# ScalarE instead of GpSimd separates the gathered rows of the next expert into 16-bit halves

### Which function is being tuned?

```python
g, idx = lax.top_k(jnp.swapaxes(aff, 1, 2), cap)          # cap = 258 tokens for each of 16 experts
xs = jax.vmap(lambda ub, ib: ub[ib])(u, flat_idx).reshape(B, N_EXPERTS, cap, D)
hid = jax.nn.silu(jnp.einsum('becd,edf->becf', xs, w_gate)) * jnp.einsum('becd,edf->becf', xs, w_up)
ys = jnp.einsum('becf,efd->becd', hid, w_down) * g[..., None]
out = zeros((T, D)).at[ib].add(ys)                        # D = 1024, F = 2048
```

### What was edited?

GpSimd's four copies into `planes` become four of ScalarE, one in each of the last four quarters of b = 3. The list is sent two quarters earlier, and VectorE reads it before quarter 1 of b = 3, not 4. The transposes are issued behind the last load of down rows (m = 23), which now waits for `planes`, and no longer behind the first load of the next expert. The joins lie at steps k = 4 to 12 of down, one or two small ones each, not at 5 to 12 in pairs; the two leftover tokens are rounded at k = 11, not 13, and their rest formed at k = 12, not 14. TensorE turns the leftover tokens after row 9, not 10.

```diff
+        JOIN_STEPS = {4: ((0, 0),), 5: ((0, 1),), 6: ((0, 2), (1, 0)), 7: ((1, 1),), 8: ((1, 2), (2, 0)),
+                      9: ((2, 1),), 10: ((2, 2), (3, 0)), 11: ((3, 1), (KD // 2, 2)), 12: ((3, 2),)}
+        REST_STEPS = {7: 0, 9: 1, 11: 2, 13: 3}
...
# SP
+                    if m == 23:
+                        sp.wait_ge(x_planed, 4 * n + 4)
+                    down_rows(n, m)
+                    if m == 23:
+                        for b in range(2):
+                            for h in range(2):
+                                sp.dma_start_transpose(x_cols[:, h, :, b * P:(b + 1) * P], planes[:, b, h, :])\
+                                  .then_inc(x_crossed, 16)
...
-                    if m == 0:
-                        sp.wait_ge(x_planed, 4 * n + 4)
                     gate_up_piece(n + 1, m)
-                    if m == 0:
-                        (the same four transposes)
...
# GpSimd
-                    pool.wait_ge(quarters, QE * n + c + 6)
+                    pool.wait_ge(quarters, QE * n + c + 4)
...
-                for b in range(2):
-                    pool.wait_ge(gathered[b], 16 * n + 32)
-                    pool.wait_ge(carrier_set, CARRIES * n + 3 + NT + b)
-                    carry_wait()
-                    for h in range(2):
-                        nc.gpsimd.tensor_copy(planes[:, b, h, :], x_halves[:, b, h]).then_inc(x_planed, 1)
...
# ScalarE
+            def part_x(n, b, h):
+                act.wait_ge(gathered[b], 16 * n + 32)
+                nc.scalar.activation(planes[:, b, h, :], x_halves[:, b, h], ACT.Copy).then_inc(x_planed, 1)
...
                 for q in range(8):
                     split_ahead(n, 8 * b + q + 3, with_finals)
+                    if parts and q >= 4:
+                        part_x(n, (q - 4) // 2, q % 2)
...
-                    gate_up(n, b)
+                    gate_up(n, b, parts=b == 3)
...
-                    if k == 13:
-                        round_x(KD // 2, XT + n + 1)
+                    for i, h in JOIN_STEPS.get(k, ()):
+                        if h < 2:
+                            join_x(n, i, h)
+                        elif i < KD // 2:
+                            round_joined(n, i)
+                        else:
+                            round_x(i, XT + n + 1)
...
# VectorE
-                    gate_up(n, b, list_at=4 if b == 3 else None)
+                    gate_up(n, b, list_at=1 if b == 3 else None)
...
-                    if k == 14:
-                        rest_of_x(KD // 2, XT * n + 2 * XT)
+                    if k in REST_STEPS:
+                        rest_of_joined(n, REST_STEPS[k])
+                    if k == 12:
+                        rest_of_x(KD // 2, XT * n + 2 * XT - 1)
...
# TensorE
-                    if k == 10:
+                    if k == 9:
                         turn_left(n)
```

More of the change, by code:

```diff
@@ L512, in encoder_kernel @@
                       (slice(768, 896), (4, 5, 6)), (slice(896, D), (7, 0, 1)))
-        CARRIES = NT + 7
+        CARRIES = NT + 5
         LEFT_STEPS = {20: 0, 21: 1, 22: 2, 23: 3, 24: 4, 25: 5, 26: 6, 28: 7, 29: 8, 30: 9,
@@ L651, in _ @@
                         gate_up_piece(n, m)
-                    else:
-                        down_rows(n, m)
+                        continue
+                    if m == 23:
[6 more added lines that the diff above has]
+                                  .then_inc(x_crossed, 16)
                 for m in range(SLOTS):
@@ L659, in _ @@
                         sp.wait_ge(left_done, 32 * n + 2 * k + 2)
-                    if m == 0:
-                        sp.wait_ge(x_planed, 4 * n + 4)
                     gate_up_piece(n + 1, m)
-                    if m == 0:
-                        for b in range(2):
-                            for h in range(2):
-                                sp.dma_start_transpose(x_cols[:, h, :, b * P:(b + 1) * P], planes[:, b, h, :])\
-                                  .then_inc(x_crossed, 16)
             for m in range(SLOTS, 24):
@@ L778, in _ @@
                 gather()
-                for b in range(2):
-                    pool.wait_ge(gathered[b], 16 * n + 32)
-                    pool.wait_ge(carrier_set, CARRIES * n + 3 + NT + b)
-                    carry_wait()
-                    for h in range(2):
-                        nc.gpsimd.tensor_copy(planes[:, b, h, :], x_halves[:, b, h]).then_inc(x_planed, 1)
                 pool.wait_ge(list_kept, 3 * n + 3)
                 pool.wait_ge(scattered, 48 * n)
-                pool.wait_ge(carrier_set, CARRIES * n + 5 + NT)
+                pool.wait_ge(carrier_set, CARRIES * n + 3 + NT)
                 carry_wait()
-                pool.wait_ge(carrier_set, CARRIES * n + 6 + NT)
+                pool.wait_ge(carrier_set, CARRIES * n + 4 + NT)
                 for j in range(2 * LEFT):
@@ L805, in _ @@
                 pool.wait_ge(quad_done, n + 1)
-                pool.wait_ge(carrier_set, CARRIES * n + 7 + NT)
+                pool.wait_ge(carrier_set, CARRIES * n + 5 + NT)
                 carry_wait()
@@ L1042, in rows_out, with gate_up @@
                                          scale=gates_now[:, b_:b_ + 1]).then_inc(y_rows_done, 1)
-            def gate_up(n, b, with_finals=False, rows_of=None):
+            def part_x(n, b, h):
+                act.wait_ge(gathered[b], 16 * n + 32)
+                nc.scalar.activation(planes[:, b, h, :], x_halves[:, b, h], ACT.Copy).then_inc(x_planed, 1)
+            def gate_up(n, b, with_finals=False, rows_of=None, parts=False):
                 for q in range(8):
                     split_ahead(n, 8 * b + q + 3, with_finals)
+                    if parts and q >= 4:
+                        part_x(n, (q - 4) // 2, q % 2)
                     if q == 0 and rows_of is not None:
@@ L1421, in rest_of_joined @@
             def rest_of_joined(n, i):
-                dve.wait_ge(x_hi_done, XT * n + XT + i + 1)
+                dve.wait_ge(x_hi_done, XT * n + XT + i + (2 if i == 3 else 1))
                 nc.vector.tensor_tensor(x_part(x_lo, i), x_whole(i), x_part(x_hi, i).bitcast(f32),
@@ L1529, in _ @@
                     add_left(n, 32 + k)
-                    if 7 <= k < 15 and k % 2 == 1:
-                        rest_of_joined(n, (k - 7) // 2)
-                    if k == 14:
-                        rest_of_x(KD // 2, XT * n + 2 * XT)
+                    if k in REST_STEPS:
+                        rest_of_joined(n, REST_STEPS[k])
+                    if k == 12:
+                        rest_of_x(KD // 2, XT * n + 2 * XT - 1)
                 gate_up(n + 1, 0, left_of=n)
```

### What did one profiled run look like?

One profiled execution on the slowest core, in us unless ns is written; L12 is line 12 of the kernel. 1 busy time (PEld: TensorE's weight loads), 2 busy tenths in 40 slices (PEclk: granted clock), 3 DMA queues, 4 the chain that ended last, 5 costly groups with the idle time before them and its releaser, 6 DMA issues.

```text
span 2429.2 us, 49981 instructions
## 1 busy us (share of the span) xinstructions
PE 2348.4 (97%) x17098; PEld 2189.0 (90%) x17098; DVE 1987.0 (82%) x2991; ACT 1322.8 (54%) x2318; POOL 973.1 (40%) x1103
## 2 busy tenths in 40 slices
PE   8958999999999999999999999999999999999996
PEld 7947989898998989899998989899998989899996
DVE  5667797979788797979889797979889797979865
ACT  5754555555546555555545555555545555555564
POOL 0003525354362535355362635345352645445111
PEclk9978999999999999999999999999999999999998
DMA  7764558586766758586666868586666858576694
GB/s 240 216 197 133 180 157 259 173 246 193 207 199 188 245 155 251 181 242 190 196 206 183 247 170 242 175 240 205 187 199 181 249 171 248 185 230 196 196 348 156
DMA packets 409171, 501.85 MB, mean 207 GB/s; under 512 B 86477, under 2 KB 358357, under 8 KB 409138
## 3 DMA queue, kind: packets, MB, share of 16 engines
q1 hardware_dynamic: 381730, 449.56, 60.1%
q0 software_dynamic: 23232, 36.67, 6.6%
q10 hardware_dynamic: 4176, 15.21, 1.6%
HBM read 443.27 MB, written 46.31 MB: 202 GB/s over the span
## 4 chain that ended last, share of the span: by engine, by line
PE 43%; DVE 18%; issue 14%; DMA 6%; SPq 4%; POOL 4%; ACT 2%; DVEq 1%; POOLq 0%; ACTq 0%
PE bank L1602 43%; DVE acc_left L1444 8%; DVE w_lo L1413 5%; DMA x_rows<-u_rows,idx 4%; SPq L666 4%; POOL planes L784 2%; DMA x_rows<-planes 2%; DVE x_lo L1423 1%; ACT w_hi L977 1%; POOL carrier L705 1%; DVE hid_lo L1511 1%; DVE hid L1496 1%; ACT planes L1016 1%; ACT marks_a L955 0%; DVEq L1443 0%
## 5 line engine op out<-in xcount | busy, mean ns | idle before, releaser
L1602 PE MATMUL bank<-x_lo,w_hi 128*128 128x260 f32 (+1 forms) x4096 | 1163.9, 284 | 10.8 <-DVE x_lo L1418 9.7
L1602 PE MATMUL bank<-x_hi,w_lo 128*128 128x258 f32 x4096 | 1150.9, 281 | 0.0
L1602 PE MATMUL bank<-x_hi,w_hi 128*128 128x256 f32 (+1 forms) x4096 | 1145.2, 280 | 0.0
L1602 PEld LDWEIGHTS bank<-x_lo,w_hi 128*128 128x128 f32 x4096 | 772.7, 189 | 29.5 <-issue 28.3
L1413 DVE TENSOR_TENSOR w_lo<-raw,w_hi 128x1024 fp32r<-128x1024 f32 x584 | 726.1, 1243 | 85.9 <-ACT w_hi L977 81.4
L1602 PEld LDWEIGHTS bank<-x_hi,w_hi 128*128 128x128 f32 x4096 | 778.5, 190 | 0.8 <-issue 0.8
L1602 PEld LDWEIGHTS bank<-x_hi,w_lo 128*128 128x128 f32 x4096 | 769.2, 188 | 0.0
L977 ACT ACTIVATE w_hi<-raw 128x1024 fp32r<-128x1024 f32 x581 | 608.6, 1050 | 203.2 <-PE bank L1602 184.3
L705 POOL TENSOR_TENSOR carrier<-carrier 128x1 f32<-128x1 f32 x390 | 152.7, 391 | 1015.7 <-ACT y_rows L1041 430.6
L1444 DVE SCALAR_TENSOR_TENSOR acc_left<-raw,hid_left,acc_left 128x1024 f32<-128x1024 f32 x330 | 433.3, 1313 | 0.0
L750 POOL DMA_INDIRECT list_rows<-pair_now,slot_now x285 | 375.7, 1318 | 93.6 <-issue 86.7
(11 more groups left out here) (220 smaller groups left out, 2296.2 us busy)
## 6 DMA issues: line engine op xcount, KB each, us to landing
raw<-in_moe_w_down SPq DMA_DIRECT2D x98, 1024.0 KB, 5.2
raw<-in_moe_w_gate SPq DMA_DIRECT2D x97, 1024.0 KB, 5.9
raw<-in_moe_w_up SPq DMA_DIRECT2D x97, 1024.0 KB, 9.1
raw_more<-in_moe_w_gate SPq DMA_DIRECT2D x31, 1024.0 KB
raw_more<-in_moe_w_up SPq DMA_DIRECT2D x31, 1024.0 KB
raw_more<-in_moe_w_down SPq DMA_DIRECT2D x30, 1024.0 KB
h_in<-in_x SPq DMA_DIRECT2D x18, 512.0 KB, 5.7
h_acc<-h_mid SPq DMA_DIRECT2D x17, 448.0 KB, 4.9
```

The costliest lines, as they stand in the source:

```text
L1602: return nc.tensor.matmul(dst, lhs, rhs, start=start, stop=stop)
```

### How fast was the old version?

| what | value |
|---|---|
| time, median of three | 2431.91 us |
| profiled execution | 2431.1 us, span 2429.2 us |
| granted clock of TensorE | 0.985 of full speed over the span, 1.00 in the pass from 1030.8 to 1168 us |
| TensorE busy | 2348.4 us (97%) |
| VectorE, ScalarE, GpSimd busy | 82%, 54%, 40% |
| one pass of the loop in that stretch, 137.2 us | PE busy 136.85, DVE 116.55, ACT 74.36, POOL 61.41 us |
| a quarter of gate and up on TensorE | 2.85 us (the records of GpSimd that wait for one quarter each stand at 1072.20, 1075.05 and 1077.89 us) |
| ScalarE: split of a step, main silu, `hid_hi`, each small copy | 1050, 380, 404, 204 ns |
| VectorE: split of a step, one `acc_left` | 1245, 1313 ns |

### Faster or slower?

Faster: a run takes 0.61% less time than it did.

The changed kernel takes 2417.68 us, median of four runs (2415.65 to 2418.45), against 2432.02 us for the kernel before in the same comparison: a ratio of 0.9939, 95% interval 0.9923 to 0.9955. The profiled execution has a span of 2415.0 us (2429.2 before), with a granted clock of 0.986 (0.985 before).

The account below looks back on a forecast made before the run. TensorE was taken to bound the loop, busy 136.85 us of a 137.2 us pass. Removing its 0.65 us wait per pass capped the gain near 9.7 us; taking 8 gave 2424 us, 2419 to 2431 in 8 of 10 cases.

Parts of the forecast that it names:

- the wait for the last `x_lo`: TensorE's wait before the next expert's first quarter, 9.7 us over 15 passes, 0.65 us each; the change takes it away.
- the cap: Gain limited to about 9.7 us, TensorE's wait, as nothing TensorE does itself is removed; 8 us of it taken.
- a chain: List, gather, halves, transposes, joins, rests, ending in TensorE's wait; with the list read earlier, transposes start some 6 us earlier.
- list read late: VectorE reads the list late, so GpSimd idles 8.23 us before its gather; reading three quarters ahead moves it 8.5 us.
- copies slow and in VectorE's way: GpSimd's four copies take up to 2.04 us each; ScalarE's replacements are estimated at 1.1 to 1.5 us each.
- ScalarE standing 3.58 us at the first join: ScalarE waits 3.58 us there for the transposes, its weight splits held up too; the change removes this.
- VectorE in arrears to the end of the pass: After ScalarE's stand at the first join, VectorE works off the backlog until the pass ends.
- the order of the leftover rest: The rest of the leftover tokens comes two steps earlier in the changed kernel; no size of its own given.
- GpSimd slows VectorE: GpSimd's copies seem to slow VectorE: a split takes 2.05 us during them, 1.23 us after them.
- some three instructions: VectorE instructions slowed by GpSimd's copies; VectorE gets back about 0.8 us for each.
- The danger named: Not faster if ScalarE runs over or a late gather holds it up; losing 1 us of TensorE per pass gives 2447 us.
- ScalarE running over: In the four quarters with copies: split 1.05, silu or hid_hi 0.6 and copy 1.5 make 3.15 us against 2.85.

### Why the wait was right and the gain too small

**What caused the gain.** Before the change TensorE stopped in each of the 15 passes (one for each expert but the last), at the first quarter of the next expert, because VectorE finished the last `x_lo` (the low parts of the next expert's tokens; last came those of the two leftover tokens) 0.06 to 1.42 us behind the last row of down. TensorE started its product 0.34 us after the recorded end of that `x_lo` in every pass, so even one that was 0.06 us late made a stop of 0.39 us. The changed kernel finishes its last `x_lo` 4.1 us ahead. The pass goes from 137.50 to 136.69 us and the kernel from 2432.02 to 2417.68 us, ratio 0.9939 (0.9923 to 0.9955).

**Right: the wait.** The prediction named the wait for the last `x_lo` as the only one that comes back with each pass, and said the change would end it. It went from 9.7 us in 15 stops to none.

**Wrong: the cap.** The step that failed is that the gain "is capped near 9.7 us", the recorded idle time of TensorE, because the change takes away "nothing that TensorE does itself"; 8 of the 9.7 us were taken. The recorded idle time is not the whole price of a stop. Matmuls overlap: without a stop the first product of the next expert starts 0.16 us before the recorded end of the one ahead of it, so a recorded wait of 0.39 us delays it by 0.55 us. It is also slower to get going: 0.38 us long and 0.23 us ahead of its successor, against 0.28 and 0.12 us. In the 14 passes after the first, with recorded stops of 0.39 to 0.88 us, a pass is longer than 136.69 us by the recorded stop plus 0.24 to 0.26 us each time. The sum: 9.7 + 15 x 0.24 = 13.3 us, and from the first row of the first down to the end of the loop 13.4 us were measured (1994.23 against 1980.88 us). The rest of the 14.3 us lies outside: 0.8 us behind the loop, in the last expert, where the profiles of the other kernels tried differ by up to 2.1 us; whether the change has a part in them is not shown.

The Trainium skill has a rule for this on the page Perfetto Trace Analysis, section "Identifying the Most-Contended Engine": matmul busy share is a poor measure of the room that is left, because matmuls are pipelined. This case agrees: TensorE is recorded as 97% busy in both kernels, and when the stops went, the recorded busy time itself fell from 2348.4 to 2345.1 us for the same 17098 matmuls.

**The reasons ahead of the wait were each more than was needed.** The prediction told a chain: list read late, copies slow and in VectorE's way, ScalarE standing 3.58 us at the first join, VectorE in arrears to the end of the pass. The chain did move as forecast: the transposes start 7.5 us earlier in the pass, counted from the first row of down, where some 6 were forecast, and ScalarE's stand is gone. The prediction named the order of the leftover rest last, as one item of several.

- The order alone (the leftover tokens turned, rounded and their rest formed one or two steps earlier), put into the kernel before, took it from 2431.45 to 2418.63 us, with GpSimd's copies and ScalarE's wait (56.8 us in 15 passes) left in place. The last `x_lo` then leads by 0.87 us in the first pass and 1.9 to 2.4 us in the others, and TensorE stops in none; the longer leads of the other kernels made no pass shorter.
- The early halves (ScalarE's copies, the early list and transposes, the spread joins) with the old order gave 2418.13 us. Either part alone ends the stop, and the second adds nothing that these runs can tell.
- The move of the copies from GpSimd to ScalarE, which the change is named for, is not needed for the gain: with the copies back on GpSimd and all else changed it took 2419.62 us, and with the old order as well 2418.90 us. In both of these kernels a pass takes about 0.07 us more in down, some 1 us in all, as TensorE's weight loads wait there for a split 9 and 5 times. Whether the move by itself, with the list, the transposes and the order as before, would also have ended the stop was not run.

**Right, but without weight: GpSimd slows VectorE.** Beside the copies a split that takes 1.22 us took 2.05 us, a sum 2.05 instead of 1.28 us, and `hid_lo` 1.26 instead of 0.42 us. These are the "some three instructions" of about 0.8 us each in the prediction; with the smaller ones the loss was 2.80 us per pass before, and 2.33 us with the copies back on GpSimd in the last quarters of gate and up. (The prediction's "up to 2.04 us" for a copy is its median; the longest took 2.10 us.) The Trainium skill, SBUF — State Buffer, section "Who interferes with whom", says that a VectorE instruction with two SBUF inputs contends with a GpSimd instruction that reads SBUF. The trace agrees for the splits, the sums and `hid_lo`, which have two such inputs, though not each that overlapped a copy was slowed: of 4.2 splits and sums per pass that did, 2 were. `hid`, which reads one input from a PSUM bank, kept its 0.41 us beside the copies. With an early list and transposes VectorE made up for the loss before the pass ended.

**The danger named did not come.** ScalarE running over was the danger: its copies took 1.04 us, not the 1.1 to 1.5 that were estimated, and TensorE's 24 quarters of gate and up kept their 68.43 us.

**Open.** With the old order and the copies early on GpSimd, VectorE is 1.2 us ahead at the end of the pass, where it was 0.06 to 1.42 us late before. It loses 0.47 us less beside the copies (2.33 against 2.80 us), which by itself is less than the shift, 1.2 us at the least. Whether the rest is owed to the earlier list and transposes, to ScalarE's wait that went with them, or to the spread joins was not taken apart.

### What carries over to other kernels?

When an engine that runs back to back stops once per pass, find the last operand it waits for and look at its place in the producer's order before moving work between engines: here an operation of 0.17 us, formed two steps earlier, gave 12.8 us by itself, as much as the whole change within the spread of the runs. Price a stop of TensorE from the starts of its matmuls with and without it, not from the recorded idle time, which showed 9.7 of the loop's 13.4 us. Two remedies that each give the lead a consumer needs do not add up.

### What did the runs show that was not expected?

A stop of TensorE cost 0.24 to 0.26 us beyond its recorded idle time in each of 14 passes, at a granted clock of 1.00, whether it was 0.39 or 0.88 us long: 0.16 us of lost overlap and about 0.08 us in the eight quarters that follow. The stop began although the operand was as little as 0.06 us late, as the product started 0.34 us after it; the smallest lead in these runs without a stop was 0.87 us.

GpSimd's copies slowed VectorE more where a `hid_lo` fell beside them (0.42 to 1.26 us), so the same four copies cost VectorE 2.80 us per pass at one place and 2.33 us at another.
